# The halo block's output projection on four 128x32 column tiles of TensorE

## What was changed

Block 0 is taken out of the common path in three places. On TensorE its row of 1024 outputs is cut into four quarters of 256 columns, each computed in a column tile of its own (32 columns of the array, 32 PSUM partitions), and all four write the same 256 PSUM columns. SyncE loads the input rows as four quarters on the matching partitions. VectorE adds the quarters one by one, and puts each at its place in the 32 rows of H2.

```diff
@@ out_a (TensorE)
                 pt = Dp[AO_PAIR[b % 3]]
+                if b == 0:
+                    for j in range(JC):
+                        for c in range(4):
+                            ins = e.matmul(pt[n * c:n * c + n, 0:D // 4], lhsT=GT[0][:, j, 0:n], rhs=WOA[:, j, D // 4 * c:D // 4 * (c + 1)],
+                                           start=(j == 0), stop=(j == JC - 1), tile_position=(0, n * c))
+                    ins.then_inc(s_ao, 1)
+                    return
@@ resid_a (VectorE)
-                e.wait_ge(d_xr[b % 4], 16 * (b // 4 + 1))
+                e.wait_ge(d_xr[b % 4], 16 * (b // 4 + 1) + (48 if b % 4 == 0 else 0))
...
+                if b == 0:
+                    for c in range(4):
+                        ins = e.tensor_tensor(out=H2[0][0:n, D // 4 * c:D // 4 * (c + 1)], in0=XR[0][n * c:n * c + n, 0:D // 4],
+                                              in1=Dp[AO_PAIR[0]][n * c:n * c + n, 0:D // 4], op=ALU.add)
+                    ins.then_inc(s_h2, 1)
+                    return
@@ load_xr (SyncE)
+                if b == 0:
+                    for c in range(4):
+                        e.dma_start(out=XR[0][n * c:n * c + n, 0:D // 4], in_=xin[0:n, D // 4 * c:D // 4 * (c + 1)]).then_inc(d_xr[0], 16)
+                    return
```

## What the kernel has to compute

```python
hn = rmsnorm(h, norm_g[0])
bg, cg, xv, z = split(hn @ a_w_in, 4)            # each (B, T, 2048)
v = bg * causal_dwconv(cg * xv, conv_w, conv_b)  # width 3
h = h + (silu(z) * v) @ a_w_out                  # (B, T, 2048) @ (2048, 1024)
# layer 2: the same shape of layer, with a causal conv of width 31
```

## Baseline

| | before |
|---|---|
| median of 3 runs (lowest to highest) | 2129.51 us (2129.08 to 2129.93) |
| the profiled execution's own time | 2133.53 us |
| its span, slowest core (all cores) | 2132.5 us (2126.6 to 2132.5) |
| TensorE (PE) busy | 2097.3 us, 98% |
| VectorE (DVE), ScalarE (ACT), GpSimd (POOL) busy | 1377.6, 848.0, 339.9 us |
| share of the ending chain: PE / DMA / DVE | 96% / 2% / 1% |
| mean granted TensorE clock, by core | 0.995 to 0.997 |

### Profiler output for the unedited kernel

How to read it: one execution, slowest core, us unless ns; L and a number is a source line. 1 busy time by engine, 2 the same in 40 slices (tenths; PEclk the granted TensorE clock), 3 DMA queues, 4 the chain that set the end, 5 groups by cost and what they waited for, 6 DMA issues and landing times.

```text
span 2132.5 us, 38365 instructions; the slowest of 8 cores (2126.6 to 2132.5 us)
## 1 busy us (share of the span) xinstructions
PE 2097.3 (98%) x12616; PEld 1041.9 (49%) x12616; DVE 1377.6 (65%) x1953; ACT 848.0 (40%) x1359; POOL 339.9 (16%) x449
## 2 busy tenths in 40 slices
PE   6999999999999999999999999999999899999998
PEld 3555454545454545444444455555555344444443
DVE  5876565666566666553333377777777579888873
ACT  5641111111111111113333367676677565555541
POOL 2420000000000000000000034343333301111112
PEclk9999999999999999999999999999999999999999
DMA  7715240304242300327896255665555777776744
GB/s 220 194 51 100 58 77 21 61 18 78 42 75 43 59 19 21 84 72 199 235 246 170 50 98 112 110 120 100 102 101 107 149 194 190 168 203 182 181 129 139
DMA packets 213221, 244.03 MB, mean 114 GB/s; under 512 B 12737, under 2 KB 180705, under 8 KB 210210
## 3 DMA queue, kind: packets, MB, share of 16 engines
q1 hardware_dynamic: 194050, 163.41, 29.4%
q0 software_dynamic: 18976, 78.16, 20.2%
HBM read 202.56 MB, written 88.24 MB: 136 GB/s over the span
## 4 chain that ended last, share of the span: by engine, by line
PE 96%; DMA 2%; DVE 1%; issue 0%; ACT 0%; SPq 0%; POOL 0%; DVEq 0%; ACTq 0%; POOLq 0%
PE D L367 41%; PE D L416 21%; PE D L386 11%; PE D L497 10%; PE D L456 10%; DMA XS<-xin 2%; PE D L435 1%; DMA WZ<-wz 1%; PE D L399 1%; PE D L353 1%; PE D L489 0%; DVE XN L754 0%; ACT UR L624 0%; SPq L1259 0%; PE D L472 0%
## 5 line engine op out<-in xcount | busy, mean ns | idle before, releaser
L367 PE MATMUL D<-HN,WA 128*128 128x512 bf16 (+2 forms) x4608 | 901.9, 358 | 1.4 <-ACT HN L574 1.4
L367 PEld LDWEIGHTS D<-HN,WA 128*128 128x128 bf16 x4608 | 451.1, 98 | 440.5 <-issue 7.1
L416 PE MATMUL D<-HN,WAB 128*128 128x460 bf16 (+4 forms) x2304 | 455.1, 358 | 0.0
L416 PEld LDWEIGHTS D<-HN,WAB 128*128 128x128 bf16 x2304 | 222.6, 98 | 221.5
L456 PE MATMUL D<-HN,WZ 128*128 128x512 bf16 x1024 | 230.6, 385 | 9.5 <-DMA WZ<-wz 9.5
L386 PE MATMUL D<-WOA,GT 128*128 128x512 bf16 (+1 forms) x1056 | 233.1, 379 | 0.0
L775 DVE TENSOR_TENSOR PC<-D,XV 128x512 f32<-128x512 f32 (+2 forms) x144 | 91.5, 636 | 201.9 <-PE D L367 201.7
L784 DVE SCALAR_TENSOR_TENSOR AA<-PC,PAR,AA 128x512 f32<-128x512 f32 (+2 forms) x288 | 200.4, 696 | 30.0
L594 ACT ACTIVATE SZA<-D 128x512 f32<-128x512 f32 (+2 forms) x144 | 79.6, 553 | 329.5 <-PE D L367 329.5
L587 ACT ACTIVATE XV<-D 128x512 f32<-128x512 f32 (+2 forms) x144 | 79.6, 553 | 327.6 <-PE D L367 327.6
L1110 POOL TENSOR_TENSOR ACC<-ACC,CVS 128x1024 f32<-128x1024 f32 x64 | 154.8, 2418 | 284.0 <-ACT CVS L634 154.1
(11 more groups left out here) (97 smaller groups left out, 1651.1 us busy)
## 6 DMA issues: line engine op xcount, KB each, us to landing
CVd<-CVS SPq DMA_DIRECT2D x256, 128.0 KB, 2.6
CVB<-CVd SPq DMA_DIRECT2D x128, 256.0 KB, 4.8
XS<-xin SPq DMA_DIRECT2D x32, 512.0 KB, 5.3
XR<-xin SPq DMA_DIRECT2D x32, 512.0 KB, 6.0
H2d<-H SPq DMA_DIRECT2D x32, 512.0 KB, 7.0
OB<-H2d POOLq DMA_DIRECT2D x32, 512.0 KB, 5.1
out<-OB POOLq DMA_DIRECT2D x31, 512.0 KB, 5.0
WA<-wa POOLq DMA_DIRECT2D x15, 1024.0 KB, 14.1
```

What stands on the lines that cost most here:

```text
L367: ins = e.matmul(bank, lhsT=WA[j % 4][:, wi, kc, :], rhs=HN[:, kc, TOFF[t]:TOFF[t] + TLEN[t]], start=(kc == 0), stop=(kc == KC - 1))
L416: ins = e.matmul(bank, lhsT=WAB[j % NWAB][:, h, kc, :], rhs=b_view(j, t, HN[:, kc]), start=(kc == 0), stop=(kc == KC - 1))
```

## Expected

TensorE was taken to bound the kernel at the halo block: 7.00 us falling to 2.06 us frees 4.94 us, counted as 4.8 for switches, so 2129.5 - 4.8 = 2124.7 us, range 2123.6 to 2128.5.

## Timing with the edit

About level: a run takes 0.25% less time than it did.

| | before | after |
|---|---|---|
| median of 12 runs each, taken in turns | 2130.82 us | 2126.05 us |
| ratio after / before (95% interval) | | 0.9975 (0.9967 to 0.9984) |
| span of the profiled execution, slowest core | 2132.5 us | 2124.4 us |
| TensorE busy | 2097.3 us | 2090.1 us |

The medians are over all twelve runs; the ratio and its interval leave out the three before and four after in which some cores show a lower granted clock, and without those the medians are 2129.93 and 2125.58 us. A ratio of 0.9975 means 0.25% faster, or 5.3 us of 2130 us, with an interval of 3.4 to 7.0 us.

What follows compares the result with a forecast made beforehand.

Steps and rivals of the forecast that it cites:

- faster by over 0.2%: Whole kernel: a time under 2125.25 us, chance 0.62; within 0.2% had 0.33, slower 0.05.
- the columns streamed set the time: Halo block on TensorE: its 7.00 us come from 16,384 columns streamed, not its rows; a quarter would be 1.75 us.
- 3.4 times from the second layer's convolution: Halo block: four tiles gain 3.4 times as in the convolution, so it takes 2.06 us and frees 4.94 us.
- The switches between tile shapes: TensorE around the halo block: a little may be lost at the switches, so 4.8 us counted instead of 4.94 us.
- four adds instead of one: Residual: four adds of 32x256 replace one of 1.21 us, off the path; the transpose needs the result some 14 us later.
- The transfer of the second group of gated columns: Transfer issued at 939.99 lands by 953.1; block 4 wants it at about 961, so TensorE does not wait.
- tiles which share all 128 rows could not stream at once: Halo block: neither streams nor weight loads overlap, 7.00 us stay and about 1 us is added: 2130.5 us; no separate chance.
- only two streams run side by side: Halo block: only two streams run at once, freeing about 3.3 us: 2126.2 us, within 0.2%; no separate chance.

## Afterwards

### Why the prediction was right

The kernel became faster by a ratio of 0.9975 (0.9967 to 0.9984), about 5.3 us, because the halo block's 64 matmuls run on four column tiles of TensorE at once: the block takes 1.86 us instead of 7.00 us, and TensorE works without a gap at this place and on to the second layer, so what it saves there comes off the kernel's time. The prediction had 4.8 us less and 2124.7 us, in a range of 2123.6 to 2128.5 us; 2126.05 us was measured, beside a kernel before that took 2130.82 us in the same comparison, 1.3 us over the figure that the prediction started from. The likeliest outcome named was faster by over 0.2%. The measured interval, 0.16 to 0.33%, reaches to both sides of that mark, and what puts the gain above it is the trace: 5.14 us are 0.24% of 2130 us.

**What bounds the block.** The prediction read from two windows of equal length, 7.00 us for 32 tokens and 6.97 us for 128, that the columns streamed set the time and not the number of tokens. That held. With the same columns in twice as many matmuls on one tile the block took 7.09 us; with two tiles at once 3.56 us, half.

**How much four tiles give.** The prediction took 3.4 times from the second layer's convolution, whose tiles are 64x64, and so expected 2.06 us. This term was sized a little too small: the block ran 7.00 / 1.86 = 3.8 times as fast, close to the full four. Its matmuls stream 256 columns where those of the convolution stream 128, so whatever is lost at the start and the end of such a stretch weighs less: the block's 1.86 us are 0.11 us over a quarter of 7.00 us, the convolution's 1.03 us 0.15 us over the 0.88 us of four full tiles. That this is the reason was not tried by itself. The Trainium skill, "TensorEngine Tiling (Array Packing)", section Theoretical Speedup, puts tiles of 32 columns at up to four times; the trace agrees.

**The switches between tile shapes.** Some 0.14 us were allowed for them, a term that the prediction took from no row. The traces show no cost of that kind that the change adds. The kernel before already ran the halo block's matmuls as 128*32, with TensorE's weight loads idle for 0.42 us before them and before the next block:

```profile
937.22 6.59 PEld L386 LDWEIGHTS D<-WOA,GT 128*32 128x32 bf16 x32 [0.42 <-issue]
944.23 7.67 PEld L386 LDWEIGHTS D<-WOA,GT 128*128 128x128 bf16 x37 [0.42 <-issue]
```

After, these idle times are 0.42 and 0.21 us. The changes of shape were there before, and the block's 1.86 us hold whatever they cost. The two small errors, 0.20 us in the block's length and 0.14 us for the switches, make the difference between 4.8 us expected and 5.14 us shown by the traces.

**Work off the path.** The prediction held that four adds instead of one would not matter. They take 1.70 us instead of 1.21 us, and the transposes that wait for their result came 8.3 us after it was ready. The transfer of the second group of gated columns, GT, which starts just after the input projection ends, was there some 7 us before block 4 wanted it. The stretch from block 1 to the second layer lasts 242.21 us after and 242.22 us before, so the gain passes through it whole.

**The ways to the other side.** The prediction named two. One was that tiles which share all 128 rows could not stream at once, since neighbours in the convolution use different row halves; that would have given 2130.5 us. The other was that only two streams run side by side, which would have given 2126.2 us. The measured 2126.05 us does not tell the second from the forecast of 2124.7 us. The block's length does: 1.86 us is far under the 7.00 us of the one and the 3.5 us of the other. Runs show what less overlap is worth. With two tiles at once the ratio was 0.9983 (0.9973 to 0.9993). With the same four tiles, loads and adds, but all steps of one tile before those of the next, the block took 5.83 us and the ratio was 0.9994 (0.9985 to 1.0004).

**Where a reader could go wrong.** The profiled spans differ by 8.1 us and the medians by 4.8 us. Of the 8.1 us, 5.14 us are the halo block; 1.28 us are an earlier start on the core that happened to be slowest, and 1.7 us lie behind the first layer, mostly in a shorter wait for weights. Those two vary from core to core within one execution, by more than that.

### What to carry to other kernels

A matmul whose stationary operand has 32 columns pays the same time as one with 128; where TensorE bounds the kernel, cut its moving side into four and give each part a column tile of its own. Put the tiles in the inner loop: with the same instructions in the other order the block took 5.83 us, against 1.86 us, and 7.09 us on one tile. The gain is what that one stretch shrinks by, so it is worth what the small block is worth: here 5.14 of 2130 us; check first that the result's layout on other partitions can be brought back by work that nobody waits for.

### What the runs showed of the hardware

- Column tiles that share all 128 rows stream different data at the same time, at nearly full gain: 1.97 times with two (7.00 / 3.56) and 3.8 times with four (7.00 / 1.86). The Trainium skill, "TensorE: Matmul & The Clock Gate", section Measured speedup vs the span model, has 2.38 times for three column tiles with 32 outputs each and 512 columns. No run here has three tiles; two and four, over 16 steps, came nearer to their number than that.
- The overlap reaches further than one pair of neighbours. With 16 matmuls of one tile before 16 of the next, each handover saved 0.42 us on average, about four matmuls' time, although only one pair of neighbours there stands on different tiles. How the engine does this was not looked into.
- A matmul of 256 columns with a weight load of its own costs next to nothing over its columns: 64 pairs took 7.09 us where 32 of 512 columns took 7.00 us, under 3 ns for each pair more.
- A matmul with 32 stationary columns takes as long as one with 128: 7.00 us and 6.97 us for 32 of them.
